# State inputs and rotation ahead of a strip's attention, scans between its steps, u projected first, and a new prologue order

## The chip, the cores and the metric

The kernel runs on the 8 cores of one Trainium2 chip. All cores run the same program on their own rows, with no exchange between them. A time is the device time in microseconds of the slowest core; what is reported is a median of several runs.

## What is computed

One encoder layer for a prompt of 4 x 4096 rows and samples of 32 x 64 rows, width 1024:

```python
def trunk_layer(x, attn, h0_re, h0_im, ...):
    q, k, v, u = jnp.split(x @ w_in, [512, 640, 768], axis=-1)      # 8 q heads, 2 kv heads of 64; u 512 wide
    a, new_k, new_v = attn(q, k, v)                 # own chunk of 64 and the two before it, sinks
    s, new_re, new_im = s5_mixer(u, h0_re, h0_im, ...)
    mix = jnp.concatenate([a, s], axis=-1) @ w_out
    h = layer_norm(DN_ALPHA * x + mix, ln1_g, ln1_b)
    g, up = jnp.split(h @ w_gate_up, 2, axis=-1)
    return layer_norm(DN_ALPHA * h + (silu(g) * up) @ w_down, ln2_g, ln2_b)

def s5_mixer(u, ...):
    # a complex diagonal recurrence h_t = a h_{t-1} + B u_t per group (16 channels, 64 states)
    y = Re(C h) + d_skip * u
    y = gelu(y)
    return y * sigmoid(y @ w_glu + b_glu)
```

`x` itself is a LayerNorm of the input. The layer also returns the last 128 rows of k and v and the last SSM states.

## The kernel before

**Work of a core.** Half a prompt: 2048 rows for which everything is computed, and before them 2048 rows (the history; zero for a first half) of which only the last SSM state and the last keys and values are needed. Then four samples, 256 rows. Rows go in strips of 512 (four tiles of 128): strips 0 to 3 are the history, 4 to 7 the main rows, strip 8 (`SAMP`) the samples, in two tiles. `NPREV` is 4, `NSTRIP` 9.

**SSM.** A strip is cut into chunks of 8 rows (`T`; 64 of them, `NC`). u is copied by 16 DMAs from row order into `Vo`, stacked by chunk (`stack_u`). TensorE (PE) makes from it each chunk's state input (`states`, L657, PSUM tile BIG). VectorE (DVE) turns these by the chunk's angle into a real recurrence: products with `cosT` and `sinT` (`rotate`, L1328), sums (L1172), a scan along the chunks (`scan_half`, L1345), and a turn back into `Hb` (`turn_half`). PE then makes y from two products: `Vo` by the table `Kst` (L747) and `Hb` by `Cmod` (L758); this is `ssm_out`, "the state output". DVE adds d_skip u (`y_skip`), ScalarE (ACT) applies gelu, PE multiplies by w_glu (`glu`, L773), ACT makes the sigmoids, and DVE multiplies into `catT` (`cat_ssm`, L1528). For the history only the final state is wanted: `history(0)` to `history(15)` on PE and DVE, then `history_end`. `conv_tables` makes `Kst`.

**Attention.** Per tile: scores into BIG, exponentials on ACT into `PT`, values (`pv`, L719), DVE's denominator and normalization (`norm`), and transposes (`attn_tr`) into `catT`. BIG is shared by scores and states.

**Mix and LayerNorm 1.** `mix(s-1, m)` (w_out by `catT`, L784) runs between the attention steps of strip s. DVE adds it to the residual in `xr` (`z1`, L1538), takes statistics (`ln1_stats`) and means (`ln1_means`, L1198). The normalized rows are transposed one strip later (`h`), as hT for the last stage, and stored from `hTb`. `xr` was made by POOL (GpSimd) from a second load of x (`residual`, L1663 to L1669: three operations on each of four tiles).

**LayerNorm 0.** DVE: `ln0_stats(s+2)` before and `ln0_means(s+2)` after `cat_ssm(s)`; POOL: the roots between them (`root`, L1637) and `ln0_apply` (L1654) into `xb`; PE transposes `xb` to `tT` for the projections of strip s+1 while strip s runs. A projection has ten column groups: u 0 to 3, q 4 to 7, k 8, v 9 (L574, L578, L581, L592; L603 gives k and v rows for the caches, `kvo`).

**What sets the order.** Each engine's program is written by hand, and semaphores order them. There is no scheduler. Each of an engine's instructions, also a DMA issue on POOL or on SyncE (SP), waits in its place in the row. PE's outputs that aren't in BIG go through two PSUM banks (`ACC`) in turn, as the list `ACC_SEQ` says: each needs ACT or DVE to have emptied the bank of the output two before. `TP_SEQ` does this for the transposes.

**POOL in strip s:** `ln0_apply(s+1)` (in strip 8: two PT memsets, L1763), the roots `ln1(s-1)`, weight casts by DMA (`cast`, each waits for one projection, by the table `CASTS`), `residual(s)`, the roots `ln0(s+2)`:

```python
CASTS = {4: ((2, (5, 0)), (3, (5, 2)), (4, (5, 3)), (5, (5, 8))), 5: ((8, (6, 4)), (9, (6, 7))),
         6: ((10, (7, 4)),)}
...
for k, key in CASTS.get(s, ()):
    cast(k, ("proj",) + key)
...
residual(s)
...
if s + 2 < NSTRIP:
    ln0(s + 2)
```

**SP in strip s:** `store_hT(s-2)`, `store_z1(s-1)`, loads of x for strip s+2, `load_xr(s)`, `stack_u(s+1)`. In strip 7 `store_cache_rows(0)`, which waits for `kvo` 1, stands ahead of `load_xr(7)`.

**Last stage.** After strip 8 an all-engine barrier, then `_ffn`: three passes over a third of the rows, gate and up by column blocks (L1904), down (L1916), LayerNorm 2. Its first matmuls (`ffn_early`, L801) stand already beside strip 8.

## Time and profile before

| | us |
|---|---|
| median of 3 runs | 1071.68 (1071.12 to 1072.07) |
| the profiled execution | 1072.43 |
| its span, slowest core (core 0) | 1070.8 |
| spans of the 8 cores | 1062.9 to 1070.8 |
| mean granted TensorE clock of the cores | 0.912 to 0.927 |
| busy, core 0: PE, DVE, ACT, POOL | 865.8, 543.8, 370.3, 347.7 |

The span goes from core 0's first to its last instruction; the time of the profiled execution is 1.6 longer. Times of rows count from the span's start. The prologue and the history last until the attention of strip 4; strips 4 to 8 follow, some 75 to 85 us each; the last stage fills the rest. A clock of 1.00 is the full 2.4 GHz.

### The profile page before, as it was taken

The numbers are of one execution on the slowest core, as the hardware profiler recorded it, in microseconds if no ns is written. First come the engines' busy times: TensorE is split into PE (matmuls) and PEld (weight loads), VectorE is DVE, ScalarE is ACT, GpSimd is POOL, SyncE is SP. The second block draws the span as 40 slices with busy tenths as digits, with TensorE's granted clock in tenths as the row PEclk, the third lists the DMA queues.
The fourth block names the chain that finished last, engine by engine and source line by source line (L and its number), as shares of the span: only waits on it lengthen the run. The fifth ranks groups of instructions, "written<-read, shape, count | busy, mean of one in ns | idle before, by whom it ended". The sixth has DMA issues, their size and how long they took to land. (4 is left out here: it accounts for less than half of the span.)

```text
span 1070.8 us, 20296 instructions; the slowest of 8 cores (1062.9 to 1070.8 us)
## 1 busy us (share of the span) xinstructions
PE 865.8 (81%) x7400; PEld 487.8 (46%) x7400; DVE 543.8 (51%) x967; ACT 370.3 (35%) x590; POOL 347.7 (32%) x303
## 2 busy tenths in 40 slices
PE   1547864776778778466759999999999999999997
PEld 1224533333434435433426555445665445666543
DVE  7987984564955856727322232452223363223355
ACT  5546342453556556344231231212122122113120
POOL 2569103083092171260400114331005142002243
PEclk9967896888879889887779999999999999999999
DMA  8745526904713503216649995118854324856021
GB/s 243 170 90 142 130 41 125 189 23 99 181 47 130 139 20 128 82 26 181 174 136 231 235 208 100 66 52 200 173 100 78 81 79 129 158 90 118 1 79 79
DMA packets 52592, 127.30 MB, mean 119 GB/s; under 512 B 9360, under 2 KB 25488, under 8 KB 52496
## 3 DMA queue, kind: packets, MB, share of 16 engines
q0 software_dynamic: 16592, 45.91, 26.7%
q1 hardware_dynamic: 35904, 80.09, 22.8%
q8 instruction: 62, 1.02, 0.4%
q14 instruction: 34, 0.28, 0.1%
HBM read 143.10 MB, written 30.10 MB: 162 GB/s over the span
## 5 line engine op out<-in xcount | busy, mean ns | idle before, releaser
L1904 PE MATMUL BIG<-d_hT,d_wgu 128*128 128x256 bf16 (+1 forms) x1376 | 233.6, 328 | 6.7 <-DVE d_actT L2007 6.7
L1904 PEld LDWEIGHTS BIG<-d_hT,d_wgu 128*128 128x128 bf16 x1376 | 135.6, 99 | 97.7 <-issue 8.7
L1916 PE MATMUL d_down<-d_wdn,d_actT 128*128 128x512 bf16 x792 | 171.4, 379 | 0.0
L2007 DVE TENSOR_TENSOR d_actT<-BIG,d_sgq 128x512 bf16<-128x512 f32 (+1 forms) x88 | 49.0, 558 | 170.3 <-PE BIG L1904 157.9
L1916 PEld LDWEIGHTS d_down<-d_wdn,d_actT 128*128 128x128 bf16 x792 | 77.5, 98 | 92.8
L1904 PE MATMUL ACC<-d_hT,d_wgu 128*128 128x256 bf16 (+1 forms) x688 | 118.0, 325 | 0.5 <-DVE d_actT L2007 0.5
L2032 POOL DMA_DIRECT2D d_wgu<-w_gate_up x62 | 33.2, 535 | 256.1 <-PE BIG L1904 177.3
L574 PE MATMUL ACC<-tT,w_inb 128*128 128x512 bf16 (+1 forms) x288 | 81.0, 439 | 26.2 <-DMA w_inb<-w_in 6.8
L1935 ACT ACTIVATE d_sgq<-BIG 128x512 bf16<-128x512 f32 (+1 forms) x88 | 43.1, 490 | 169.6 <-PE BIG L1904 161.7
L556 PE MATMUL TP<-identb,xb 128*128 128x128 bf16 x416 | 40.4, 259 | 75.4 <-ACT xb L921 38.6
L1904 PEld LDWEIGHTS ACC<-d_hT,d_wgu 128*128 128x128 bf16 x688 | 67.3, 98 | 44.8 <-issue 1.0
L784 PE MATMUL ACC<-w_outb,catT 128*128 128x512 bf16 x288 | 68.5, 394 | 6.9 <-DVE Atok L1510 4.4
L1947 ACT ACTIVATE d_z<-d_z,d_nmr,d_rstd 128x1024 f32<-128x1024 f32 x17 | 21.1, 1241 | 148.0 <-DVE d_nmr L1980 148.0
L556 PEld LDWEIGHTS TP<-identb,xb 128*128 128x128 bf16 x416 | 32.2, 117 | 80.6 <-issue 80.2
L950 ACT ACTIVATE tT<-TP,consts_t 128x512 bf16<-128x512 bf16 (+1 forms) x88 | 57.4, 744 | 25.6 <-PE TP L556 25.6
L2007 DVE TENSOR_TENSOR d_actT<-ACC,d_sgq 128x512 bf16<-128x512 f32 (+1 forms) x44 | 24.5, 558 | 77.4 <-PE ACC L1904 76.8
L574 PEld LDWEIGHTS ACC<-tT,w_inb 128*128 128x128 bf16 x288 | 30.3, 111 | 67.5 <-issue 51.4
L1968 DVE TENSOR_TENSOR d_z<-d_down,d_r1q 128x512 f32<-128x512 f32 x36 | 24.8, 688 | 57.4 <-PE d_down L1916 56.9
L1637 POOL TENSOR_TENSOR rstd<-rstd,mhalf 128x2 f32<-128x2 f32 x26 | 18.1, 702 | 107.6 <-DVE rstd L1193 107.6
L2060 POOL TENSOR_TENSOR d_yo<-d_z,d_G 128x1024 f32<-128x1024 f32 x17 | 40.0, 2353 | 30.5 <-ACT d_z L1947 30.5
L1935 ACT ACTIVATE d_sgq<-ACC 128x512 bf16<-128x512 f32 (+1 forms) x44 | 21.6, 490 | 81.7 <-PE ACC L1904 80.6
L2038 POOL TENSOR_TENSOR d_r1q<-d_r1q,d_B 128x1024 f32<-128x1024 f32 x18 | 46.2, 2583 | 7.7 <-DVE d_r1q L1959 7.6
(207 smaller groups left out, 1279.4 us busy)
## 6 DMA issues: line engine op xcount, KB each, us to landing
d_wgu<-w_gate_up POOLq DMA_DIRECT2D x66, 512.0 KB, 7.0
z_sc<-xr SPq DMA_DIRECT2D x18, 512.0 KB, 5.7
d_r1q<-z_sc SPq DMA_DIRECT2D x18, 512.0 KB, 11.6
xt<-xprev SPq DMA_DIRECT2D x16, 512.0 KB, 9.6
xt<-xmain SPq DMA_DIRECT2D x16, 512.0 KB, 6.9
xr<-xmain SPq DMA_DIRECT2D x16, 512.0 KB, 12.1
y_main<-d_yo SPq DMA_DIRECT2D x16, 512.0 KB, 2.6
wdn_bf<-w_down POOLq DMA_DIRECT2D x11, 512.0 KB, 9.5
```

The source lines that it names most:

```text
L556: ins = pe.transpose(out=bank[:, k2 * 512 + m * 128:k2 * 512 + (m + 1) * 128], in_=xb[:, m, kt * 128:(kt + 1) * 128], identity=identb[:])
L574: ins = pe.matmul(bank[:, 0:W], lhsT=w_inb[:, kt, c0:c0 + 128], rhs=tT[:, kt, 0:W], start=st, stop=sp_)
L784: ins = pe.matmul(out, lhsT=catT[:, kt, m * 128:(m + 1) * 128], rhs=w_outb[:, kt, h * 512:(h + 1) * 512], start=kt == 0, stop=kt == KT - 1)
L950: ins = act.activation(out=dst[:, kt, 0:WID[s]], in_=bank[:, k2 * 512:k2 * 512 + WID[s]], func=AF.Identity, scale=gcol[:, gi, kt:kt + 1], ...
L1904: ins = pe.matmul(gu_bank(u, g)[:, 0:cn], lhsT=wgu[b][:, kt, g * 128:(g + 1) * 128], rhs=hT[p % 2][:, kt, c0:c0 + cn], start=kt == 0, stop ...
L1916: ins = pe.matmul(dnb[h][:], lhsT=actT[:, j, n * 128:(n + 1) * 128], rhs=wdn[:, j, h * 512:(h + 1) * 512], start=j == 0, stop=j == NJ - 1)
L1935: act.activation(out=sgq[u % 2][:, 0:cn], in_=gu_bank(u, 0)[:, 0:cn], func=AF.Silu).then_inc(si, 1)
L1968: dv.tensor_tensor(out=z2[m][:, h * 512:(h + 1) * 512], in0=dnb[h][:], in1=r1q[n % 4][:, h * 512:(h + 1) * 512], op=ALU.add).then_inc(za, 1)
L2007: dv.tensor_tensor(out=actT[:, j, c0:c0 + cn], in0=gu_bank(u, 1)[:, 0:cn], in1=sgq[u % 2][:, 0:cn], op=ALU.mult).then_inc(am, 1)
L2032: pl.dma_start(out=wgu[b][:].rearrange("p a b -> p (a b)"), in_=dr["w_gu"][q % NJ]).then_inc(w_in[b], 16)
L2038: pl.tensor_tensor(out=r1q[n % 4][:], in0=r1q[n % 4][:], in1=B1[:], op=ALU.add).then_inc(r_b, 1)
L2060: pl.tensor_tensor(out=yo[m][:], in0=z2[m][:], in1=G2[:], op=ALU.mult).then_inc(y_m, 1)
```

## The change

No operation is added to or taken from the arithmetic. What moves:

- **PE, strips 5 to 8.** `states(s)` and `mix(s-1, 0)` now stand ahead of `attention(s)`, and all four transposes of `xb` inside it. After attention comes u of strip s+1 (groups 0 to 3), then the state output, then q, k and v beside the glu matmuls (`BESIDE_GLU`: 4, 5; 6; 7, 8, 9). `kvo` 1 follows the state output, `kvo` 0 and 2 follow group 9. `scores(s)` waits for the rotation of its own strip.
- **DVE, strips 5 to 8.** `rotate(s)` first, then `z1(s-1, 0)`, the rotation's sums, and then in turn: the next `z1`, a `norm`, LayerNorm 1 statistics, and half a scan or half a turn. For strip 8 `states_samp` is cut in two likewise.
- **u.** `Vo` is double. `stack_u(s)` waits for the state output of strip s-2 rather than s-1. The odd history strips stage u in `Vo[1]`.
- **hT.** `hTb` is gone: hT passes through `tT`, and x's evacuation to `tT` waits for that store.
- **Prologue.** Histories 0 and 1 stand between strip 3's transposes, the later ones earlier in the row, `conv_tables` in two halves. On DVE strip 5's statistics follow history 9, its means history 10. On POOL its roots and `ln0_apply(5)` stand ahead of the w_out loads and the PT memsets.
- **SP** loads x of strip s+2 without waiting for the states of strip s. `load_wgu` waits for `kvo` 2.
- **DMA scratch** for descriptors: 4096 bytes in place of 8192.

`CASTS`, and the places of `residual`, of the roots `ln0(s+2)` and of `store_cache_rows`, are as before.

```diff
--- before.py
+++ after.py
@@ -75,7 +75,8 @@
-U_GROUPS, Q_GROUPS, KV_GROUPS = [0, 1, 2, 3], [4, 5, 6, 7], [8, 9]
+U_GROUPS = [0, 1, 2, 3]
+BESIDE_GLU = ((4, 5), (6,), (7, 8, 9))
...
 for _s in range(5, NSTRIP):
+    ACC_SEQ += [(("mix", _s - 1, 0, h), "dve") for h in range(2)]
...
@@ -144,7 +146,7 @@
 def build_nc():
-    nc = bass.Bass("TRN2", target_bir_lowering=False, dynamic_dma_scratch_size=8192)
+    nc = bass.Bass("TRN2", target_bir_lowering=False, dynamic_dma_scratch_size=4096)
...
@@ -442,18 +451,18 @@
                 def stack_u(s):
 
                     wait_acc_free(sp, ("proj", s, 3))
-                    if s > NPREV:
-                        sp.wait_ge(acc_mm, ACC_AT[("ssm", s - 1, 3)] + 1)
-                    src = u2[s % 2][:] if is_out(s) else ust
+                    if s > NPREV + 1:
+                        sp.wait_ge(acc_mm, ACC_AT[("ssm", s - 2, 3)] + 1)
+                    src = u_rows(s)
...
@@ -491,7 +500,7 @@
                     if s + 2 < NSTRIP:
-                        sp.wait_ge(s_mm, s - NPREV + 1)
                         for m in range(TILES[s + 2]):
                             load_x(4 * (s + 2) + m)
...
                 def scores(s, m, b):
                     P = row0(s) + m
                     if m == 0:
-                        pe.wait_ge(s_fr, max(1, s - NPREV))
+                        pe.wait_ge(s_fr, s - NPREV + 1)
...
@@ -806,12 +815,15 @@
                     if s == NPREV:
                         proj(s + 1, FILL[0])
+                    else:
+                        states(s)
+                        mix(s - 1, 0)
                     scores(s, 0, 0)
                     scores(s, 0, 1)
                     for m in range(4):
-                        if s > NPREV:
-                            mix(s - 1, m)
-                        elif m > 0:
+                        if s > NPREV and m < 3:
+                            mix(s - 1, m + 1)
+                        elif s == NPREV and m > 0:
                             proj(s + 1, FILL[m])
...
@@ -827,7 +839,8 @@
                     if NPREV < s < SAMP:
-                        transposes("x", s + 1, (1, 2))
+                        transposes("x", s + 1, (1, 2, 3))
+                        attn_tr(s, 3)
...
@@ -847,30 +860,33 @@
-                transposes("x", 3)
+                transposes("x", 3, (0, 1))
+                history(0)
+                transposes("x", 3, (2,))
+                history(1)
+                transposes("x", 3, (3,))
                 for n in range(4):
                     proj(3, (n,))
-                    if n > 0:
-                        history(n - 1)
+                    history(2 + n)
                 proj(3, (4, 5))
-                history(3)
                 transposes("x", 4, (0, 1))
-                history(4)
+                history(6)
...
+                proj(4, (0, 1))
+                history(8)
+                for n in (2, 3):
                     proj(4, (n,))
                     history(7 + n)
-                conv_tables()
+                conv_tables(range(4))
                 history(11)
-                for n in range(4, 8):
+                conv_tables(range(4, 8))
+                history(12)
+                for n in range(4, 7):
                     proj(4, (n,))
-                    history(8 + n)
-                proj(4, (8, 9))
+                    history(9 + n)
+                proj(4, (7, 8, 9))
...
@@ -881,27 +897,22 @@
                 for s in range(NPREV + 1, NSTRIP):
                     attention(s)
-                    states(s, (0,))
                     if s + 1 < NSTRIP:
-                        transposes("x", s + 1, (3,))
-                    states(s, (1, 2, 3))
-                    if s + 1 < NSTRIP:
-                        attn_tr(s, 3)
-                        kv_out(s + 1, kvo_first(s + 1))
-                        proj(s + 1, Q_GROUPS + KV_GROUPS)
-                        kv_out(s + 1, kvo_last(s + 1))
-                        proj(s + 1, U_GROUPS[:1])
+                        proj(s + 1, U_GROUPS)
                     else:
                         transposes("h", s - 1)
                     ssm_out(s)
+                    if s + 1 < NSTRIP:
+                        kv_out(s + 1, kvo_first(s + 1))
                     for half in range(2):
                         if s + 1 < NSTRIP:
-                            proj(s + 1, U_GROUPS[1 + half:2 + half])
+                            proj(s + 1, BESIDE_GLU[half])
                         else:
                             ffn_early(0, half)
                         glu(s, half)
                     if s + 1 < NSTRIP:
-                        proj(s + 1, U_GROUPS[3:])
+                        proj(s + 1, BESIDE_GLU[2])
+                        kv_out(s + 1, kvo_last(s + 1))
...
                 def ev_tT(kind, s, groups=range(4)):
-                            wait_acc_written(act, ("proj", s - 1, {4: 9, 5: 7}.get(s - 1, 5 if s == NPREV else 3)))
+                            wait_acc_written(act, last_proj(s - 1))
+                        if s > NPREV + 2:
+                            act.wait_ge(hT_o, 16 * (s - NPREV - 2))
...
@@ -1140,26 +1150,27 @@
-                        ev_kvo(kvo_first(s + 1))
-                        ev_proj(s + 1, 4)
                         ln1(s - 1, (0, 1))
-                        ev_proj(s + 1, 5)
-                        ev_proj(s + 1, 6)
+                        ev_proj(s + 1, 0)
+                        ev_proj(s + 1, 1)
                         ln1(s - 1, (2, 3))
-                        for n in (7, 8, 9):
-                            ev_proj(s + 1, n)
-                        ev_kvo(kvo_last(s + 1))
-                        ev_proj(s + 1, 0)
+                        ev_proj(s + 1, 2)
+                        ev_proj(s + 1, 3)
                     else:
                         ln1(s - 1, range(4))
                         ev_tT("h", s - 1)
                     gelus(s)
+                    if s + 1 < NSTRIP:
+                        ev_kvo(kvo_first(s + 1))
...
                 def rotate(s):
-                    if s > NPREV + 1:
-                        dv.wait_ge(hT_o, 16 * (s - NPREV - 1))
+                    if s > NPREV:
+                        dv.wait_ge(cat_d, 4 * (s - NPREV))
...
                                 own.did(ins)
+
+                def rotate_sums(s):
+
                     own.settle()
...
@@ -1564,9 +1582,13 @@
                 for h in range(16):
                     history(h)
+                    if h == 9:
+                        ln0_stats(5)
+                    if h == 10:
+                        ln0_means(5)
                 history_end()
-                ln0(5)
                 rotate(4)
+                rotate_sums(4)
...
@@ -1586,23 +1608,31 @@
                 for s in range(NPREV + 1, NSTRIP):
+                    if s < SAMP:
+                        rotate(s)
+                    else:
+                        states_samp()
+                    z1(s - 1, 0)
+                    if s < SAMP:
+                        rotate_sums(s)
                     for m in range(4):
-                        if s > NPREV:
-                            z1(s - 1, m)
+                        if m < 3:
+                            z1(s - 1, m + 1)
                         if m < TILES[s]:
                             norm(s, m)
-                        if s > NPREV and m % 2 == 1:
-                            ln1_stats(s - 1, m - 1)
-                    if s > NPREV:
-                        ln1_means(s - 1)
+                        if m % 2 == 0:
+                            ln1_stats(s - 1, m)
+                        if m == 3:
+                            ln1_means(s - 1)
+                        if s < SAMP:
+                            if m % 2 == 0:
+                                scan_half(m // 2)
+                            else:
+                                turn_half(s, m // 2)
                     if s < SAMP:
-                        rotate(s)
-                        for half in range(2):
-                            scan_half(half)
-                            turn_half(s, half)
                         carry(s)
                     else:
-                        states_samp()
+                        recur_samp()
...
@@ -1629,7 +1659,7 @@
                 def load_wgu(b):
 
-                    wait_acc_written(pl, ("proj", SAMP, 3))
+                    wait_acc_written(pl, ("kvo", 2))
@@ -1738,20 +1768,19 @@
                 ln0_apply(4)
                 expand_c(1)
                 cast(0, ("proj", 3, 5))
-                cast(1, ("proj", 4, 1))
                 pl.wait_ge(g_cm, 2)
                 pl.dma_start(out=w_glub[:], in_=dr["w_glu"].rearrange("(k p) c -> p k c", p=128)).then_inc(wo_in, 16)
+                cast(1, ("proj", 4, 1))
+                ln0(5)
+                ln0_apply(5)
                 wait_acc_written(pl, ("kmm", 7))
                 pl.wait_ge(hh_end, 2)
                 for h in range(2):
                     pl.dma_start(out=w_outb[:, 4 * h:4 * h + 4, :], in_=w_out_v[:, 4 * h:4 * h + 4, :]).then_inc(wo_in, 16)
-                ln0(5)
-                pl.wait_ge(ln0_rs, 12)
                 for i in range(2):
                     for b, rows, cols in ((0, slice(0, 64), slice(64, 128)), (1, slice(64, 128), slice(0, 64))):
                         pl.memset(PT[i][rows, b, :, :, cols], 0.0).then_inc(pz0, 1)
                         pl.wait_ge(pz0, 2 * i + b + 1)
-                ln0_apply(5)
```

The order of the instructions at three places, as matmul or vector rows with the engine's line, what it writes and reads, the tile's shape and the count. PE, from the end of strip 5's state output to strip 6's first scores, before (L574 are the last three projections of strip 6, u 1 to 3; L773 the glu of strip 5, L700 scores, L784 mix):

```order
L758 MATMUL ACC<-Hb,Cmod 32x64 x64
L574 MATMUL ACC<-tT,w_inb 128x512 x8
L773 MATMUL ACC<-yg,w_glub 128x512 x8
L574 MATMUL ACC<-tT,w_inb 128x512 x8
L773 MATMUL ACC<-yg,w_glub 128x512 x8
L574 MATMUL ACC<-tT,w_inb 128x512 x8
L700 MATMUL BIG<-qT,kT 128x512 x4
L784 MATMUL ACC<-w_outb,catT 128x512 x16
```

After, at the same place (L586 to L600 are the projections, L782 the glu, L665 the states of strip 6, L793 its first mix, L709 scores):

```order
L767 MATMUL ACC<-Hb,Cmod 32x64 x64
L586 MATMUL ACC<-tT,w_inb 128x512 x16
L782 MATMUL ACC<-yg,w_glub 128x512 x8
L586 MATMUL ACC<-tT,w_inb 128x512 x8
L782 MATMUL ACC<-yg,w_glub 128x512 x8
L586 MATMUL ACC<-tT,w_inb 128x512 x8
L589 MATMUL ACC<-tT,w_inb 128x512 x8
L600 MATMUL ACC<-w_inb,tT 128x128 x32
L665 MATMUL BIG<-Vo,Wst 128x64 x64
L793 MATMUL ACC<-w_outb,catT 128x512 x16
L709 MATMUL BIG<-qT,kT 128x512 x4
L793 MATMUL ACC<-w_outb,catT 128x512 x16
```

Before, groups 4 to 9 and 0 stood ahead of the output. Now u stands there; group 4 of strip 6 comes behind the output, group 7 behind the last glu, and strip 6 begins with its states and a mix.

DVE, the start of strip 6, before (L1528 ends strip 5, L1198 are the means of strip 7, L1538 the residual adds, L1172 to L1510 a normalization):

```order
L1528 TENSOR_TENSOR catT<-yg,sg 128x512 x4
L1198 SCALAR_TENSOR_TENSOR nmr<-mv,rstd 128x2 x2
L1538 TENSOR_TENSOR xr<-ACC,xr 128x512 x2
L1172 TENSOR_TENSOR den<-ACC,consts_t 128x4 x2
L1505 RECIPROCAL den<-den 128x8
L1510 TENSOR_TENSOR Atok<-ACC,den 128x4x64 x2
L1538 TENSOR_TENSOR xr<-ACC,xr 128x512 x2
```

After (L1335 and L1339 are the rotation's copies and products, L1183 its sums; L1359 is the first scan):

```order
L1546 TENSOR_TENSOR catT<-yg,sg 128x512 x4
L1209 SCALAR_TENSOR_TENSOR nmr<-mv,rstd 128x2 x2
L1335 COPY M<-Hc 128x16 x2
L1339 TENSOR_TENSOR M<-BIG,cosT 128x16x64 x2
L1339 TENSOR_TENSOR G<-BIG,sinT 128x16x64 x2
L1556 TENSOR_TENSOR xr<-ACC,xr 128x512 x2
L1183 TENSOR_TENSOR M<-M,G 128x16x64 x2
L1556 TENSOR_TENSOR xr<-ACC,xr 128x512 x2
L1183 TENSOR_TENSOR den<-ACC,consts_t 128x4 x2
L1523 RECIPROCAL den<-den 128x8
L1528 TENSOR_TENSOR Atok<-ACC,den 128x4x64 x2
```

The rotation has moved from behind all four normalizations to the first place behind the means of strip 7.

PE, end of the turn of strip 7 (its rows are half as wide, since they project strip 8), before; the first row is `kvo` 1:

```order
L657 MATMUL BIG<-Vo,Wst 128x64 x48
L735 MATMUL TP<-identb,Atok 128x128 x4
L603 MATMUL ACC<-w_inb,tT 128x256 x8
L578 MATMUL ACC<-tT,w_inb 128x256 x32
L581 MATMUL ACC<-tT,w_inb 128x256 x8
L592 MATMUL ACC<-w_inb,tT 128x128 x16
L603 MATMUL ACC<-w_inb,tT 128x256 x8
L574 MATMUL ACC<-tT,w_inb 128x256 x8
L747 MATMUL ACC<-Vo,Kst 32x128 x28
```

After, with `kvo` 1 as the second row here and `kvo` 2 as the last but one:

```order
L767 MATMUL ACC<-Hb,Cmod 32x64 x64
L611 MATMUL ACC<-w_inb,tT 128x256 x8
L586 MATMUL ACC<-tT,w_inb 128x256 x16
L782 MATMUL ACC<-yg,w_glub 128x512 x8
L586 MATMUL ACC<-tT,w_inb 128x256 x8
L782 MATMUL ACC<-yg,w_glub 128x512 x8
L586 MATMUL ACC<-tT,w_inb 128x256 x8
L589 MATMUL ACC<-tT,w_inb 128x256 x8
L600 MATMUL ACC<-w_inb,tT 128x128 x16
L611 MATMUL ACC<-w_inb,tT 128x256 x8
L665 MATMUL BIG<-Vo,Wst 128x32 x64
```

`kvo` 1 now stands behind the whole state output of strip 7 (its last row is the first one shown), and `kvo` 2 behind everything else of the strip.

## Rows read from the trace of the kernel before

**Rows 1.** Busy us (instructions) by stretch: stretch, us, PE, PEld, DVE, ACT, POOL; PEclk, DMA share, GB/s
```profile
212.30:222.20 9.90, 5.93 (x387) 5.44 (x386) 5.82 (x11) 3.65 (x5) 5.80 (x3) 0.76 0.16 33
...
314.70:390.10 75.40, 58.47 (x801) 32.96 (x800) 50.63 (x88) 41.71 (x67) 31.35 (x22) 0.89 0.33 99
...
549.00:1070.00 521.00, 508.61 (x2856) 280.34 (x2856) 183.42 (x295) 108.81 (x170) 130.09 (x116) 0.99 0.55 122
```

**Rows 2.** Waits between 217 and 540 us: who waited, for whom; total us, times, longest
```profile
DVE nmr L1198 <- POOL rstd L1637: 24.7, 9, 7.9
```

**Rows 3.** Timeline of PE, prologue: start, us, instruction; in brackets the idle time before, releaser
```profile
174.05 1.86 PE L556 MATMUL TP<-identb,xb 128*128 128x128 bf16 x16 [21.98 <-POOL xb L1654]
```

**Rows 4.** Timeline of DVE, prologue (same columns)
```profile
100.81 1.13 DVE L1198 SCALAR_TENSOR_TENSOR nmr<-mv,rstd 128x2 f32<-128x2 f32 x1 [0.50 <-POOL rstd L1637]
...
106.87 1.42 DVE L1360 TENSOR_TENSOR M<-BIG,a_T 128x256 f32<-128x256 f32 x4 [4.93 <-PE BIG L675]
...
154.46 0.43 DVE L1172 TENSOR_TENSOR ht<-a_Rh,a_p 128x16 f32<-128x16 f32 x4
...
166.40 0.48 DVE L1324 COPY M<-Hc 128x16 f32<-128x16 f32 x2
180.75 2.35 DVE L1328 TENSOR_TENSOR M<-BIG,cosT 128x1024 f32<-128x1024 f32 x2 [13.86 <-PE BIG L657]
```

**Rows 5.** Timeline of DVE, strips 5 and 6
```profile
243.49 0.16 DVE L1198 SCALAR_TENSOR_TENSOR nmr<-mv,rstd 128x2 f32<-128x2 f32 x1 [7.93 <-POOL rstd L1637]
...
331.19 0.16 DVE L1172 TENSOR_TENSOR den<-ACC,consts_t 128x4 f32<-128x4 f32 x1 [0.30 <-PE ACC L726]
...
332.50 0.68 DVE L1186 BATCH_NORM_STATS2 stats<-xr 128x6 f32<-128x512 f32 x1
...
336.23 0.68 DVE L1538 TENSOR_TENSOR xr<-ACC,xr 128x512 f32<-128x512 f32 x1
...
350.50 2.35 DVE L1328 TENSOR_TENSOR M<-BIG,cosT 128x1024 f32<-128x1024 f32 x2
...
355.22 2.36 DVE L1172 TENSOR_TENSOR M<-M,G 128x1024 f32<-128x1024 f32 x2
357.68 2.37 DVE L1345 TENSOR_TENSOR_SCAN G<-rho,M 128x520 f32<-128x520 f32 x2
360.16 1.31 DVE L1172 TENSOR_TENSOR M<-G,cosT 128x520 f32<-128x520 f32 x2
```

**Rows 6.** Timeline of PE, strips 6 and 8
```profile
377.90 3.54 PE L574 MATMUL ACC<-tT,w_inb 128*128 128x512 bf16 x8
...
388.31 1.89 PE L574 MATMUL ACC<-tT,w_inb 128*128 128x512 bf16 x8
...
474.83 0.27 PE L719 MATMUL ACC<-vc,PT 128*64 128x65 bf16 x2
...
519.89 3.57 PE L801 MATMUL BIG<-d_hT,d_wgu 128*128 128x512 bf16 x8
```

**Rows 7.** Timeline of POOL, strips 5 and 8
```profile
294.98 1.20 POOL L1663 TENSOR_SCALAR xr<-xr,rstd,nmr 128x1024 f32<-128x1024 f32 x1 [13.84 <-DMA xr<-xmain]
...
320.38 1.38 POOL L1637 TENSOR_TENSOR rstd<-rstd,mhalf 128x2 f32<-128x2 f32 x2
...
472.34 1.16 POOL L1763 MEMSET PT<- 64x512 bf16 x2
```

**Rows 8.** Timeline of SP's queue, strip 7
```profile
462.60 10.06 SPq L450 DMA_DIRECT2D Vo<-u  x16
```

**Rows 9.** DMA issues, whole run, last row 425 to 450 us: KB each, median us to landing
```profile
d_wgu<-w_gate_up POOLq DMA_DIRECT2D x66, 512.0 KB, 7.0
z_sc<-xr SPq DMA_DIRECT2D x18, 512.0 KB, 5.7
...
xr<-xmain SPq DMA_DIRECT2D x4, 512.0 KB, 5.9
```

**Rows 10.** The page's costliest groups: line, xcount; busy, mean ns; idle before, releaser
```profile
L2032 POOL DMA_DIRECT2D d_wgu<-w_gate_up x62 | 33.2, 535 | 256.1 <-PE BIG L1904 177.3
```

88 lines of the change are left out of this document (46 added, 42 removed).

## The prediction

> **What bounds the kernel now.** The profiled execution of before took 1072.43 us (span 1070.8 on its slowest core, core 0); the median of the three runs is 1071.68, so a result against the profile is lowered by 0.75 us. I read the busy table by stage first, then the waits, then each engine's order of time around the waits that the change touches.
>
> From 549 us to the end TensorE (PE) is busy 508.6 of 521 us at a clock of 0.99 [rows 1]. The change leaves that stage alone, so what counts is when it starts, that is, when PE begins its early matmuls, at 519.89 [rows 6]. Ahead of it no engine is full: in strip 6 (314.7 to 390.1) PE is busy 58.5 of 75.4 us, VectorE (DVE) 50.6, GpSimd (POOL) 31.4 [rows 1]. The strips are bound by a loop of waits. Two are to be seen: DVE waits for the LayerNorm root on POOL (24.7 us over 9 times [rows 2]), since that root stands behind the residual work; and PE sits idle 21.98 us at 174 us, until POOL has normalized strip 5 [rows 3].
>
> **Prologue.** DVE's 16 history steps run from 106.87 to 154.46; history_end and the statistics of strip 5 fill the time to 166.40; then DVE waits for strip 4's states and rotates at 180.75 [rows 4]. In the changed order the first two history steps don't wait for strip 3's projections. DVE is free for them at 101.9 (the second mean at 100.81 lasts 1.13 [rows 4]), so the steps start at 102.1, 4.8 earlier. Strip 5's statistics, 6.4 us, and its means, 0.6, now stand among the steps, where PE's and POOL's work waits for nothing longer. The steps end at 102.1 + 46.3 + 7.0 = 155.4, history_end's 4.2 (4 of the 11.9 us up to 166.40) gives 159.6. PE has strip 5's rows from POOL long before; its transposes are now held by ScalarE (ACT), busy till about 158 with strip 4's last work, so states end near 162.4. DVE rotates at 162.6 rather than 180.75: **18.1 us gained**. Bounds: 16, if history and transposes meet worse, 20, if ACT does not hold them. The second u buffer ends an earlier wait of PE; DVE's chain to 101.9 doesn't pass through it, so it is worth nothing by itself.
>
> **Strip 5 begins.** PE would reach it 18.1 earlier, at 217.4. But DVE's first work there now is the rotation, queued behind the means of strip 6. These waited for POOL until 243.49 [rows 5] and end at 245.2; shifted, DVE is free at 227.1, and with two copies its rotation starts at R5 = 227.3.
>
> **What a strip costs now.** I follow DVE from a rotation start R through its new order, durations from [rows 5]. Four products read PSUM, 4.65 (350.50 to 355.22 less the gap); first residual add 1.35; sums 2.4, to R+8.4. Scores may only start at R+4.65, after which PE is slow, so mix 1 ends at R+10.8; second add to 11.6; values and the first normalization (1.4 from its second denominator at 331.19 to 332.50) to 13.9. Then LayerNorm statistics 3.3 (3.7 in [rows 5], from 332.50 to 336.23, with a slow last step), scan 2.5, add and normalization with PE's values between them 3.5, turn 4.1 (0.1 more than its three pairs), add and normalization 3.4, statistics 3.3, scan 2.5, normalization 1.4: R+37.9. Means 0.4 and the second turn 4.1 set the states ready at R+42.4. PE can't project u before the last normalization and the transposes behind it: start R+38.6; 9.0 us for four groups (7.3 at full clock and 1.7 more for a slow start, as 3.54 against 1.89 at 377.90 [rows 6]): R+47.7. The state output takes 10, the 9.9 of strip 4, where nothing stood in its way [rows 1]; bounds 8 and 12. Then q 5.4, gate 2.05, wait 1.25, q 1.9, gate 2.1, q, k, v 5.7: next strip ready at **R+76.1**, against 75.4 in strip 6 before. DVE's work has been moved out of one wait into another stretch; the strip itself gains nothing. T6 = 227.3 + 76.1 = 303.4 (314.7 before: 11.3 of the 18.1 left).
>
> **POOL's queue, which the change leaves as it was.** In strip 5 it holds, in this order, two weight casts that wait for projections 4 and 7 of strip 6, then residual(5), then the roots of strip 7. Before, those projections were done before the states were ready: residual(5) started at 294.98 after a DMA wait, ran to 320.4, and the roots, which release DVE, came at 320.38 [rows 7]. Now projection 7 is nearly the last work of the strip: 299.5 (T6 less 3.9). Residual takes 25.4, so it ends at 325.0, with roots and means 326.7. DVE's rotation of strip 6 stands behind those means: **R6 = 327.0**, 21.3 after the 305.7 at which states are ready. PE, too, waits behind it, as scores need the rotation's reads.
>
> In strip 6 the single cast waits for projection 4 of strip 7, after the state output: R6 + 57.7 + 3.5. I add 2 us, since hT of strip 4 now passes through tT and its store must land before x overwrites it. The nearest row has 5.7 us for half that size [rows 9], so 11.4 for 1024 KB, of which about 9 are hidden; bounds 0 and 5. So residual(6) starts at R6+63.4, ends at +88.8, one root and means give **R7 = R6 + 89.9 = 416.9**, 8.5 behind its states. The page "DMA: Bandwidth & Descriptors" of the Trainium skill, section on the anatomy of a GpSimd DMA, fits 2.0 us plus bytes over 436 GB/s: an estimate of 4.4 us for this store, which would be wholly hidden and make the result 4 us less; its fit is for another queue.
>
> **Strip 7 and SyncE (SP).** On SP four cache-row stores wait for kvo 1, ahead of the four xr loads and the 16 copies of strip 8's u. Before, kvo 1 was the first thing after attention, and held up neither; the u copies, at 462.60 [rows 8], waited for the state output. Now kvo 1 stands behind the state output and ACT's gelus: 416.9 + 2 + 38.6 + 5.5 (half-width u) + 10 + 2 = 475.0. The four stores take 2.6 (about 0.63 each, as 16 copies take 10.06 [rows 8]) and a landing 5.9 [rows 9]; that puts residual(7) at 483.5, its end at 508.9 (472.2 before), then the PT memset [rows 7] and two exponentials: values of strip 8 start at 511.5, against 474.83 [rows 6], **36.7 late**. The u copies, 10 us [rows 8], make states(8) at most 4 us late, beside this wait.
>
> From there to the early matmuls before took 45.1 us (474.83 to 519.89 [rows 6]). Now mix 1 (5.0) and the states with the rotation's first part (4.9) are already done, while one statistics group (3.0) stands in between: 38.2. The early matmuls start at 511.5 + 38.2 = 549.7, 29.8 later. 1072.43 + 29.8 - 0.75 = **1101.5 us**.
>
> **The descriptor scratch** is halved for all of POOL's DMAs. Before, an expert-weight load is issued in 535 ns and its idle time ends with PE [rows 10]; nothing there shows a full ring. I price it at 0; the other end is a load that can't start before the last has landed (rival D). By the same page (sections on terms and on the swizzle) a descriptor has 16 bytes and a 128-partition load of 1 MiB emits 9 per engine and side; as an estimate 4096 bytes hold 256, so it too says 0.
>
> **Rivals.**
> A, the other side: both queue waits are covered. It decides at residual(5): if that ends by T6 + 2.3, DVE's rotation is not held; it must then start 21.3 us sooner, and likewise residual(6) by 8.5 and the PT memset by 12.5. For it: POOL is busy only 31.4 of 75.4 us [rows 1]. Against it: each queue is in order and the awaited projection stands late in PE's row. Gain back 42.3: 1059, faster.
> B: POOL binds as I say, but DVE's chain is shorter or PE's clock stays high, 4 to 6 us in each of three strips: 1084 to 1089. For it: I added a slow start to each u projection.
> C: the interleaved DVE chain is longer, as each scan and turn now keeps PSUM banks from PE: 4 us in three strips, 1113.5. For it: PE's bank turns each wait for DVE.
> D: the smaller ring lets a weight load start only when the last has landed, each 7.0 us [rows 9]. On average that would do (521 / 66 = 7.9 us of PE's time a load [rows 1, 9]), but loads bunch where gate and up run; at 2 us lost on each, 66 times 2, above 1200.
>
> **How the numbers follow.** Forecast 0.68 (own range 1092 to 1110), B 0.10, C 0.08, A 0.10, D 0.04. The prologue's bounds (2 each way), three state outputs (2 each) and the store (3) don't all add: 10 to 12 each way. Leaving out A and D holds 86 in 100, so the range is 1083 to 1114. Faster by over 0.2% (what a measurement of this kernel can tell from no change): A, and a little of mixtures of A and B, 0.12; within 0.2%: 0.02; slower: 0.86.
>
> **What would show it.** Right: PE's 22 us idle at 174 is gone and strip 4 rotates near 163; POOL's first residual instruction of strip 5 starts right after a cast's issue and that after q and k projections; DVE has one idle of some 15 to 20 us ended by POOL's rstd ahead of strip 6's rotation, a smaller one ahead of strip 7's; PE's attention stretch is longer, its state output shorter than 14 us; the values of strip 8 start near 511. Wrong: rotations that follow the states within 3 us (A), u projections at full clock (B), attention over 43 us from rotation to states ready (C), weight loads in the last stage that start later than PE frees them (D).

## The result and the profile after

| | median us | against before, 95% |
|---|---|---|
| before, run beside it | 1071.88 | 1 |
| changed | 1118.67 (1117.07 to 1122.70, 4 runs) | 1.0435 (1.0399 to 1.0471) |

The change costs 46.8 us. The forecast was 1101.5, with a range of 1083 to 1114: the sign and the waits that it named were right, several of its terms were too small, and the time lies outside the range. In some executions of every kernel one die or both run at a lower granted clock and take longer; the medians in this document are over all executions, the ratios over the others alone, so runs are compared below by their ratios (0.1% is 1.1 us). The profiled execution of the changed kernel took 1122.70; its slowest core was core 4, no longer core 0. The page of that core has:

```profile
span 1120.8 us, 20294 instructions; the slowest of 8 cores (1111.1 to 1120.8 us)
...
PEclk9868988887877887887677999999999999999999
```

All further rows are of core 0 (span 1112.3), like those of before. Busy time by stretch, with the columns of [rows 1]: the state output of strip 4, strip 6, and the last stage.

```profile
194.90:207.50 12.60, 6.20 (x385) 5.83 (x386) 5.71 (x10) 3.76 (x5) 8.40 (x5) 0.64 0.38 66
308.80:412.40 103.60, 65.59 (x798) 36.46 (x801) 50.74 (x87) 42.45 (x66) 45.32 (x27) 0.73 0.25 74
590.00:1110.00 520.00, 505.38 (x2807) 280.14 (x2856) 183.53 (x295) 109.37 (x172) 129.90 (x116) 0.99 0.56 121
```

The last stage is as before. Strip 6, now counted from its states to those of strip 7, takes 103.6 us for the work that took 75.4 from scores to scores, at a clock of 0.73 in place of 0.89. The waits between 217 and 590 us say on what. Each row has who waited, for whom, then total us, times and longest:

```profile
POOL wdn_bf L1655 <- PE ACC L586: 65.5, 3, 27.0
...
DVE nmr L1209 <- POOL rstd L1667: 45.7, 7, 27.8
...
PE BIG L709 <- DVE G L1339: 41.3, 3, 22.8
```

This is one chain, read from the top. POOL stands with a weight cast until PE has projected q (L586). DVE stands for POOL's root, 45.7 us where [rows 2] has 24.7. And PE's scores stand for DVE's rotation. DVE's timeline has it at the start of each strip (compare [rows 4, 5]):

```profile
163.98 2.35 DVE L1339 TENSOR_TENSOR M<-BIG,cosT 128x1024 f32<-128x1024 f32 x2 [3.18 <-PE BIG L665]
...
226.92 0.76 DVE L1209 SCALAR_TENSOR_TENSOR nmr<-mv,rstd 128x2 f32<-128x2 f32 x1 [0.87 <-POOL rstd L1667]
227.60 2.42 DVE L1335 COPY M<-Hc 128x16 f32<-128x16 f32 x2
229.91 2.34 DVE L1339 TENSOR_TENSOR M<-BIG,cosT 128x1024 f32<-128x1024 f32 x2
...
331.71 0.16 DVE L1209 SCALAR_TENSOR_TENSOR nmr<-mv,rstd 128x2 f32<-128x2 f32 x1 [27.78 <-POOL rstd L1667]
...
332.70 2.35 DVE L1339 TENSOR_TENSOR M<-BIG,cosT 128x1024 f32<-128x1024 f32 x2
...
424.77 2.35 DVE L1339 TENSOR_TENSOR M<-BIG,cosT 128x1024 f32<-128x1024 f32 x2
```

And POOL's, which names the cause (compare [rows 7]):

```profile
293.32 0.60 POOL L1655 DMA_DIRECT2D wdn_bf<-w_down  x1 [27.03 <-PE ACC L586]
305.49 0.52 POOL L1655 DMA_DIRECT2D wdn_bf<-w_down  x1 [11.57 <-PE ACC L586]
306.04 1.20 POOL L1693 TENSOR_SCALAR xr<-xr,rstd,nmr 128x1024 f32<-128x1024 f32 x1
...
330.88 1.38 POOL L1667 TENSOR_TENSOR rstd<-rstd,mhalf 128x2 f32<-128x2 f32 x2
...
397.48 0.62 POOL L1655 DMA_DIRECT2D wdn_bf<-w_down  x1 [26.86 <-PE ACC L586]
...
491.26 1.19 POOL L1693 TENSOR_SCALAR xr<-xr,rstd,nmr 128x1024 f32<-128x1024 f32 x1 [28.42 <-DMA xr<-xmain]
```

Residual(5) starts behind the second cast, and the root that DVE needs comes 25 us later. In strip 7 SP's row does the same: the cache rows wait for `kvo` 1, and residual(7) waits for the `xr` loads that stand behind them (SP's row, compare [rows 8]).

```profile
484.45 0.52 SPq L477 DMA_DIRECT2D kwin_s<-kvo  x1
...
487.03 1.92 SPq L449 DMA_DIRECT2D xr<-xmain  x4
489.10 10.65 SPq L459 DMA_DIRECT2D Vo<-u  x16
```

PE, with rows for those of [rows 6]: the state output of strip 5, the first values and the output of strip 8, and the first early matmuls.

```profile
279.91 0.68 PE L756 MATMUL ACC<-Vo,Kst 128*32 128x128 bf16 x32
280.39 0.42 PE L767 MATMUL ACC<-Hb,Cmod 128*32 128x64 bf16 x27
283.62 0.49 PE L767 MATMUL ACC<-Hb,Cmod 128*32 128x64 bf16 x37 [2.81 <-issue]
283.97 0.68 PE L756 MATMUL ACC<-Vo,Kst 128*32 128x128 bf16 x32
284.45 0.68 PE L767 MATMUL ACC<-Hb,Cmod 128*32 128x64 bf16 x58
287.37 0.29 PE L767 MATMUL ACC<-Hb,Cmod 128*32 128x64 bf16 x6 [2.24 <-issue]
...
519.08 0.27 PE L728 MATMUL ACC<-vc,PT 128*64 128x65 bf16 x2
...
555.57 0.56 PE L767 MATMUL ACC<-Hb,Cmod 128*32 128x32 bf16 x47 [5.10 <-issue]
...
561.59 0.30 PE L767 MATMUL ACC<-Hb,Cmod 128*32 128x32 bf16 x16 [4.57 <-issue]
...
563.36 2.79 PE L810 MATMUL BIG<-d_hT,d_wgu 128*128 128x512 bf16 x7 [0.48 <-issue]
```

Inside the output PE stands for stretches that no semaphore of the kernel ends ("issue"). From the end of the first to the start of the second PE does 37, 32 and 58 matmuls, 127 with as many weight loads. In strip 8 the two stands take 9.7 us. Before, one took 3.72 there, and a wait for DVE another 3.78:

```profile
512.09 0.69 PE L758 MATMUL ACC<-Hb,Cmod 128*32 128x32 bf16 x64 [3.78 <-DVE Hb L1480]
...
518.50 0.30 PE L758 MATMUL ACC<-Hb,Cmod 128*32 128x32 bf16 x16 [3.72 <-issue]
```

What ends such a stand is in the DMA record. The page's part on DMA queues has a kind "instruction", and its queue q8 moves packets of 16384 bytes, three during an output. The queues in the stand of 5.10 us in strip 8 of the changed kernel (packets, MB, share):

```profile
q1 hardware_dynamic: 848, 1.14, 63.4%
...
q8 instruction: 1, 0.02, 2.4%
```

On all eight cores, before and after, 146 "issue" stands of over 0.5 us lie in the five outputs. In every one the last packet of q8 has landed 1.1 to 1.6 us before PE goes on. So PE stands until its next instructions have been fetched.

### The profile page after: what moved, and what is told of

Its sections match the earlier page's. It is cut to its first block and busy times, and to the rows that moved or that the text cites. A ratio compares the mean times of both kernels' runs of the same rounds, so it can differ in the third digit from the quotient of the medians.

```text
span 1120.8 us, 20294 instructions; the slowest of 8 cores (1111.1 to 1120.8 us)
## 1 busy us (share of the span) xinstructions
PE 879.1 (78%) x7400; PEld 490.3 (44%) x7400; DVE 538.4 (48%) x967; ACT 371.7 (33%) x590; POOL 359.3 (32%) x303
## 5 line engine op out<-in xcount | busy, mean ns | idle before, releaser
L564 PE MATMUL TP<-identb,xb 128*128 128x128 bf16 x416 | 39.5, 257 | 61.5 <-ACT xb L932 39.9
L1933 PEld LDWEIGHTS ACC<-d_hT,d_wgu 128*128 128x128 bf16 x688 | 67.3, 98 | 44.8 <-issue 1.0
L793 PE MATMUL ACC<-w_outb,catT 128*128 128x512 bf16 x288 | 78.0, 433 | 4.5 <-DVE Atok L1528 3.1
L962 ACT ACTIVATE tT<-TP,consts_t 128x512 bf16<-128x512 bf16 (+1 forms) x112 | 74.0, 749 | 11.6 <-PE TP L564 11.6
L1667 POOL TENSOR_TENSOR rstd<-rstd,mhalf 128x2 f32<-128x2 f32 x26 | 21.7, 837 | 122.8 <-DVE rstd L1204 122.8
L1684 POOL TENSOR_SCALAR xb<-xt,rstd,nmr 128x1024 bf16<-128x1024 f32 x22 | 43.8, 1997 | 51.7 <-PE TP L564 49.2
L709 PE MATMUL BIG<-qT,kT 64*128 64x512 bf16 x68 | 12.4, 434 | 52.5 <-DVE G L1339 44.1
L793 PEld LDWEIGHTS ACC<-w_outb,catT 128*128 128x128 bf16 x288 | 30.5, 110 | 47.6 <-issue 25.0
```

The lines of the kernel that those rows point to most:

```text
L564: ins = pe.transpose(out=bank[:, k2 * 512 + m * 128:k2 * 512 + (m + 1) * 128], in_=xb[:, m, kt * 128:(kt + 1) * 128], identity=identb[:])
L793: ins = pe.matmul(out, lhsT=catT[:, kt, m * 128:(m + 1) * 128], rhs=w_outb[:, kt, h * 512:(h + 1) * 512], start=kt == 0, stop=kt == KT - 1)
L962: ins = act.activation(out=dst[:, kt, 0:WID[s]], in_=bank[:, k2 * 512:k2 * 512 + WID[s]], func=AF.Identity, scale=gcol[:, gi, kt:kt + 1], ...
L1667: pl.tensor_tensor(out=buf[:, n:n + 2], in0=buf[:, n:n + 2], in1=mhalf[:].broadcast_to([128, 2]), op=ALU.pow).then_inc(rs, 1)
L1684: pl.tensor_scalar(out=xb[:, m, :], in0=x_tile(t)[0][:], scalar1=rstd0[:, t:t + 1], scalar2=nmr0[:, t:t + 1], op0=ALU.mult, op1=ALU.add).t ...
L1933: ins = pe.matmul(gu_bank(u, g)[:, 0:cn], lhsT=wgu[b][:, kt, g * 128:(g + 1) * 128], rhs=hT[p % 2][:, kt, c0:c0 + cn], start=kt == 0, stop ...
```

## The experiments

Theory: POOL's and SP's rows, left as they were, wait for projections that are now late, and hold the rotation that PE needs. Rivals: the DVE chain or the clock by themselves; the new order of strips costs time even without these waits. Each ratio is to the kernel before, run beside it. The changed kernel stands at 1.0435.

| run | median us | ratio, 95% |
|---|---|---|
| casts_early | 1091.84 | 1.0200 (1.0144 to 1.0255) |
| casts_early_cache_late | 1080.12 | 1.0081 (1.0055 to 1.0107) |
| prologue_only | 1058.25 | 0.9865 (0.9847 to 0.9882) |
| strips_only | 1135.89 | 1.0586 (1.0536 to 1.0636) |
| u_copies_after_output | 1086.73 | 1.0125 (1.0097 to 1.0153) |
| u_copies_after_memset | 1082.69 | 1.0103 (1.0081 to 1.0126) |
| prologue_memset | 1053.27 | 0.9815 (0.9795 to 0.9834) |
| prologue_memset_roots | 1043.68 | 0.9732 (0.9718 to 0.9747) |
| casts_behind_residual | 1073.86 | 1.0013 (0.9993 to 1.0034) |
| casts_behind_memset | 1072.79 | 1.0006 (0.9989 to 1.0023) |
| quiet_output (one execution) | 1109.22 | |
| scratch_4096 | 1072.49 | 1.0005 (0.9993 to 1.0016) |
| changed_all_roots | 1067.79 | 0.9948 (0.9922 to 0.9974) |
| prologue_all_roots | 1045.35 | 0.9754 (0.9703 to 0.9805) |
| prologue_roots_casts_behind | 1045.42 | 0.9747 (0.9721 to 0.9772) |

### The two queues

**casts_early**, against the changed kernel:

```diff
-  5: ((8, (6, 4)), (9, (6, 7))), 6: ((10, (7, 4)),)
+  5: ((8, (6, 0)), (9, (6, 2))), 6: ((10, (7, 0)),)
```

> The changed kernel, with one table altered: POOL's weight casts of strip 5 wait for u groups 0 and 2 of strip 6 in place of groups 4 and 7, the cast of strip 6 for u group 0 of strip 7. Theory (POOL's row holds the rotation: casts, then residual, then the root that DVE waits for): residual(5) starts near 280, once its x has landed, and its root comes near 307; DVE rotates strip 6 at about 309.5 rather than 332.7 (core 0), strip 7 at about 390 rather than 424.8. All behind shifts by 35: about 1084 us. Rival 1 (the strips' cost is DVE's own longer chain and the slower TensorE clock, the POOL wait only fills time that would be lost anyway): under 5 us, above 1113. Rival 2 (the x loads of residual(5) and (6) become the next bound, since load_xr waits for the stores of z1): half of the gain, about 1100.

Three keys in a table give back 2.35% (1.0435 to 1.0200), about 25 us; 35 were expected. POOL's root is in time, so Rival 1 is out, but the rotation now waits for PE:

```profile
309.51 0.22 DVE L1209 SCALAR_TENSOR_TENSOR nmr<-mv,rstd 128x2 f32<-128x2 f32 x2
315.61 2.35 DVE L1339 TENSOR_TENSOR M<-BIG,cosT 128x1024 f32<-128x1024 f32 x2 [5.65 <-PE BIG L665]
```

DVE is ready at the forecast 309.5; the states come 5.65 us later. The stands in strip 5's output are a part of it: 10.2 us here, 5.1 in the changed kernel. Why they grew is taken up below.

**casts_early_cache_late**, on top of it:

```diff
-                    if s == SAMP - 1:
-                        store_cache_rows(0)
                     load_xr(s)
...
                     if s == SAMP - 1:
+                        store_cache_rows(0)
                         store_cache_rows(1)
```

> As the run before, and on SP's queue the four cache-row stores that wait for kvo 1 stand behind load_xr(7) and stack_u(8). Theory (these stores hold residual(7), whose end opens the PT memset and strip 8's second exponentials): residual(7) starts some 10 us or more sooner against strip 7's rotation, values of strip 8 start about 46 us after strip 7's last state turn (468.0 to 519.1 is 51 in the changed kernel); 9 us less than the run before, about 1075. Rival (the stacked u of strip 8, 16 copies of 10 us, lands too late by itself: states(8) waited 6 us for it): 4 us or less. Neither theory sees it clearly below the kernel before, 1072.

1.19% less (1.0200 to 1.0081), about 12 us, more than the 9 expected: SP's wait is real too, and its gain comes on top of POOL's.

### The two halves of the change

**prologue_only** is the kernel before with the changed order of histories, `conv_tables` and strip 5's LayerNorm (without the second buffer for u). **strips_only** is the changed kernel with the prologue of before.

> The kernel before with the changed prologue alone: histories 0 and 1 between strip 3's transposes, split conv_tables, strip 5's LayerNorm statistics beside the history steps on DVE and its roots and application ahead on POOL. My prediction's term: 18.1 us gained at rotate(4), 16.8 measured in the changed kernel on core 0 (180.8 to 164.0). Theory (the strips are one chain in which nothing is due at a fixed time): the whole gain arrives, 1055. Rival (something later, a weight load or a transfer, is due by itself, or the missing second stage for u takes part of it): 1060 to 1068.

> The changed kernel with the prologue of before (order of histories, conv_tables and strip 5's LayerNorm on PE, DVE and POOL). Theory (terms add): the strips' new order costs what the total lost plus the prologue's gain, 1118.7 + 16.8, about 1135. Rival (the prologue's gain was already lost in a wait of the new strip order at strip 5, where the rotation stands behind residual(4) and its root): 1119 to 1125.

The prologue gains 1.35% (14.6 us), the strips cost 5.86%; 1.0586 times 0.9865 is 1.0443, and 1.0435 was measured. The two parts add, to within the intervals. The prologue alone, a part of the change, is faster than the kernel before. That it gave 14.6 us, and not the 16.8 of core 0, is no loss on the way: over the eight cores strip 4's rotation starts at 179.8 us on average before, at 165.6 in the changed kernel and at 165.4 in prologue_only, 14.2 and 14.4 earlier.

### PE's gaps in the state output

**u_copies_after_output** puts the wait for `("ssm", s - 1, 3)` back into `stack_u`. **u_copies_after_memset** adds POOL's PT memsets ahead of residual(7).

> As casts_early_cache_late (1080.1), and the 16 copies of u of strip s+1 wait again for the state output of strip s, as in the kernel before. In casts_early_cache_late SP issues them at 364.8 to 378.7, beside the state output (364 to 377), and in that output PE stands for stretches that the profile ends with issue (42 us over all strips on core 7, about 17 on core 0 of the kernel before, where the copies came after it). Theory 1 (the copies hold back the fetching of PE's instructions): these gaps fall to 15 to 22 us and each output is 4 to 8 us shorter; the copies then land about 14 us behind the output's end, just ahead of the next states; 1066 to 1072. Rival 1 (the gaps come with the output itself, whose 774 short instructions follow u's projection without a pause, whatever the queues carry): gaps stay at about 40, and late u copies cost up to 3 us a strip, 1078 to 1088.

> As u_copies_after_output, and POOL's two PT memsets for strip 8 stand ahead of residual(7), not behind it. Theory (the values of strip 8 wait for the memsets, which wait for residual(7)): they start 6 us sooner, 5 to 6 us less than u_copies_after_output. Rival (something else of strip 8 is as late, its copied u or the LayerNorm of strip 7): 2 us or less.

Theory 1 fell for the copies: with them out of the output, the gaps over the five outputs still sum to 39.5 to 44.8 us on the eight cores (38.1 to 50.9 in casts_early_cache_late), and the run is not faster (1.0125 against 1.0081, with intervals that just meet). The memsets bring 2 to 4 us here, and the two intervals overlap.

But the u copies are small. **casts_behind_residual** tests the 512 KB casts, which casts_early had moved to just ahead of the output. It is the changed kernel with the cache rows late, the keys of before, and this:

```diff
-                    for k, key in CASTS.get(s, ()):
-                        cast(k, ("proj",) + key)
+                    if s == NPREV:
+                        for k, key in CASTS.get(s, ()):
+                            cast(k, ("proj",) + key)
...
                     if s + 2 < NSTRIP:
                         ln0(s + 2)
+                    if s > NPREV:
+                        for k, key in CASTS.get(s, ()):
+                            cast(k, ("proj",) + key)
```

> The changed kernel with the cache rows late (as in casts_early_cache_late) and the casts of strips 5 and 6 with their own keys again, but behind residual(s) and the roots in POOL's row. Theory 1 (bulk transfers lengthen PE's gaps inside the state output): the gaps of strips 5 and 6, 6.5 and 5.2 us for the first of each on core 0 of casts_early_cache_late, fall to the 3 to 4 of the changed kernel, where no cast ran ahead of them; 1075 against 1080.1. Rival 1 (the gaps come from the row of PE itself): gaps of 5 to 7 stay and the time is within 2 us of 1080.

Casts and gaps in casts_early_cache_late, strips 5 and 6 (POOL's issues, then PE's gaps):

```profile
275.84 0.60 POOL L1654 DMA_DIRECT2D wdn_bf<-w_down  x1 [7.10 <-PE ACC L581]
280.35 0.52 POOL L1654 DMA_DIRECT2D wdn_bf<-w_down  x1 [3.92 <-PE ACC L581]
...
359.01 0.62 POOL L1654 DMA_DIRECT2D wdn_bf<-w_down  x1 [6.68 <-DVE Hb L1425]
```

```profile
289.84 0.69 PE L766 MATMUL ACC<-Hb,Cmod 128*32 128x64 bf16 x37 [6.46 <-issue]
...
372.06 0.35 PE L755 MATMUL ACC<-Vo,Kst 128*32 128x128 bf16 x7 [5.22 <-issue]
```

The same gaps in casts_behind_residual, where the casts go out at 304 and 384:

```profile
286.78 0.53 PE L766 MATMUL ACC<-Hb,Cmod 128*32 128x64 bf16 x37 [3.45 <-issue]
...
365.83 0.35 PE L755 MATMUL ACC<-Vo,Kst 128*32 128x128 bf16 x7 [2.20 <-issue]
```

Each first gap is 3.0 us shorter, and the run 0.7% faster (1.0081 to 1.0013): a 512 KB cast that runs into the output lengthens PE's stand. All eight cores agree. The first gap of strip 5 falls from 6.2 to 7.0 us to 2.8 to 4.8, and that of strip 6 from 4.1 to 7.6 to 2.2 to 3.0. **quiet_output** takes every load out of the output. It is casts_behind_residual with the wait of u_copies_after_output and this:

```diff
                 def load_xr(s):
+                    if s > NPREV:
+                        sp.wait_ge(acc_mm, ACC_AT[("ssm", s, 3)] + 1)
```

> As casts_behind_residual, and in strips 5 to 8 both the x loads for the residual and the u copies wait for the state output of their strip, so that no load, copy or cast is issued during it. The time means little, since the residual work then starts some 20 us later. Read are PE's gaps inside the outputs of strips 5 to 7. Theory 1 (transfers hold back the fetching of instructions): their sum per strip falls from 6 to 11 us to under 3. Rival 1 (fetching is slower than 774 short instructions are done, with no need of any transfer): 5 us or more a strip stay.

```profile
285.28 0.46 PE L768 MATMUL ACC<-Hb,Cmod 128*32 128x64 bf16 x37 [2.35 <-issue]
289.29 0.29 PE L768 MATMUL ACC<-Hb,Cmod 128*32 128x64 bf16 x6 [2.61 <-issue]
...
376.79 0.23 PE L768 MATMUL ACC<-Hb,Cmod 128*32 128x64 bf16 x6 [2.35 <-issue]
380.28 0.27 PE L757 MATMUL ACC<-Vo,Kst 128*32 128x128 bf16 x7 [1.69 <-issue]
385.59 0.72 PE L768 MATMUL ACC<-Hb,Cmod 128*32 128x64 bf16 x40 [3.83 <-issue]
```

5.0 us in strip 5 and 7.9 in strip 6 remain with nothing beside them but the instruction packets themselves; on average over the cores it is 4.3, 5.3 and 4.4 in strips 5 to 7, where casts_behind_residual has 5.2, 4.1 and 6.1. So neither theory holds alone: a part of the gap belongs to PE's own row of short instructions, and bulk transfers add to it. The strongest case is strip 8. There core 0 of quiet_output moves 0.05 MB beside the output and the changed kernel 3.72 MB, most of it the store of hT and its loads for the last stage. The stands of quiet_output in strip 8:

```profile
538.81 0.55 PE L768 MATMUL ACC<-Hb,Cmod 128*32 128x32 bf16 x47 [0.92 <-issue]
...
543.18 0.30 PE L768 MATMUL ACC<-Hb,Cmod 128*32 128x32 bf16 x16 [2.92 <-issue]
```

The two stands sum to 3.0 to 4.6 us on the eight cores, against 7.7 to 12.4 in the changed kernel. The packets show where the time goes: in strip 8 of the changed kernel the first one starts, on average over the cores, 2.4 us after PE has stopped; in quiet_output it starts 1.2 us before.

### What the new order of strips is worth by itself

**casts_behind_memset** adds the memsets to casts_behind_residual, **prologue_memset** to prologue_only.

> As casts_behind_residual, and the two PT memsets ahead of residual(7): the changed order of strips with all three of its queue waits gone. By u_copies_after_memset against u_copies_after_output (4.0 less) 1070 to 1076. If it lies at 1071 or above, the new order of the strips is worth nothing against the old one even without these waits, since it holds the prologue's 14.6 us; if my sum of a strip (76.1 us against 75.4) were right, it would come out at 1054 to 1060.

> As prologue_only (1058.25), and the two PT memsets ahead of residual(7). In the kernel before ACT's second exponential of strip 8 waited 8.1 us for the memset and PE 6.2 us for ACT. Theory: 6 us less, 1052. Rival (the stretch is given back at strip 8's states or z1): 1056 to 1058.

> As prologue_memset, and in strips 5 and 6 POOL takes the LayerNorm roots of strip s+2 ahead of the residual work of the fourth tile, 6.2 us sooner. In prologue_only DVE waits 17.7 us over 9 times for these roots, up to 6.8 each, ahead of the first residual add of the next strip. Theory (DVE's first add is due then and PE's next steps wait for it): 5 us in each of two strips, 1041 to 1044. Rival (PE's first mix and scores run meanwhile and the add is early enough): under 2 us, 1050 to 1052.

**prologue_memset_roots** holds the order of before. It takes the prologue, the memsets and this:

```diff
                     for m in range(TILES[s]):
+                        if m == 3 and NPREV < s and s + 2 < NSTRIP:
+                            ln0(s + 2)
```

In this order the memsets bring 5.0 us (0.9865 to 0.9815) and the roots 9.6 (to 0.9732), each about as expected. In the new order the memsets bring nothing that can be told (1.0013 to 1.0006), where 4.0 were expected. DVE's waits for POOL's roots between 217 and 540 us, core 0, in prologue_only and then in prologue_memset_roots:

```profile
DVE nmr L1201 <- POOL rstd L1643: 20.0, 10, 6.9
```

```profile
DVE nmr L1201 <- POOL rstd L1643: 7.8, 10, 1.4
```

With the three queue waits gone, the new order of strips (casts_behind_memset, 1.0006) still loses to the old one with the same prologue and memsets (prologue_memset, 0.9815) by 1.9%. **changed_all_roots** and **prologue_roots_casts_behind** have in common the prologue, the memsets, the casts behind the residual work and the roots ahead of the fourth tile in strips 4 to 6. What still differs is the rest of the change as a whole: the order of the strips on PE, DVE and ACT, with the double `Vo`, hT through `tT` and SP's row that go with it.

> As casts_behind_memset (1072.8), and in strips 4 to 6 POOL takes the roots of strip s+2 ahead of the fourth tile of the residual work. In strip 5 of casts_behind_memset DVE's rotation starts at 231.2 on core 0, though the states are ready at 222 and DVE's last product of strip 4 is done near 226; PE's scores and its second mix wait behind the rotation. Theory (DVE's row ahead of the rotation is bound by the root, as I forecast for strip 5): 2 to 3 us less at strip 5 and nothing later, since the roots of strips 5 and 6 are no longer late; about 1070. Rival (DVE's row is bound by its own products into catT, which run slowly beside POOL): 1 us or less.

> As prologue_memset_roots (1043.7), with the roots ahead of the fourth tile in strip 4 also. There DVE waits 1.4 and 0.85 us for them: theory 2 us less, 1041.7; rival 0, as DVE's two small operations then only move and PE's second mix is late by its own.

> As prologue_all_roots, with the casts of strips 5 and 6 behind the residual work instead of just ahead of the state output. Theory (a cast that runs at the start of a state output adds about 3 us to PE's first gap in it, as casts_early_cache_late against casts_behind_residual showed): the first gaps of strips 5 and 6 are 2 to 3 us with the casts ahead and fall by 1 us or so each, 1 to 3 us less in all. Rival (with the old order PE waits there for DVE anyway, which gives its instruction queue the time): nothing.

They stand at 0.9948 and 0.9747: 2.0%, 21 to 22 us for the new strips, the queue waits apart. The roots gave 6 us (1.0006 to 0.9948) against the 2 to 3 expected. In the old order, roots in strip 4 and casts behind give nothing that can be told. With the casts behind, the first gaps did fall by about 1 us each, on average over the cores (1.8 to 0.7 in strip 5, 2.7 to 1.9 in strip 6), and the time did not move: there PE waits for DVE anyway. Busy time and clock of the two, first changed_all_roots, then prologue_roots_casts_behind:

```profile
230.00:300.00 70.00, 49.53 (x633) 25.03 (x632) 44.17 (x88) 33.16 (x53) 30.21 (x19) 0.80 0.43 114
300.00:375.00 75.00, 56.43 (x772) 30.73 (x771) 46.43 (x85) 37.73 (x60) 29.24 (x19) 0.86 0.38 107
```

```profile
230.00:300.00 70.00, 52.34 (x763) 28.77 (x764) 52.36 (x94) 35.64 (x58) 24.95 (x17) 0.95 0.30 102
300.00:375.00 75.00, 60.02 (x842) 33.76 (x842) 50.68 (x92) 44.73 (x72) 35.38 (x24) 0.93 0.35 108
```

In the same stretches the old order gets 130 and 70 more matmuls done. From the start of strip 4's output to the first early matmul it takes 291.9 us (195.1 to 487.0), the new one 314.2 (198.4 to 512.6). The five outputs are 15 us shorter in the new order (60.8 against 75.7 in sum); the stretches between them are 37 us longer (253.4 against 216.2). In the old order DVE rotates and scans while PE projects q, k and v. In the new one the rotation can only start when these are done, and PE then has little but one mix until the rotation has read BIG. How much of the 37 us is that lost overlap and how much the clock, no run tells apart.

**scratch_4096** is the kernel before with the smaller scratch.

> The kernel before with the descriptor scratch of 4096 bytes in place of 8192 alone. My prediction priced it at 0: within 0.2% of 1072. Rival D of the prediction (weight loads that wait for one another): over 100 us slower. The trace of the changed kernel, with 7.0 us to landing as before, speaks for 0.

1.0005: nothing, as the prediction's term said, and Rival D is out.

## Why the prediction was wrong

The two queue waits were where the prediction had them. What failed are sizes in its sum. On core 0 the early matmuls came at 563.36, 13.7 us after the 549.7 forecast: 2.6 by the start of strip 5's rotation, 2.8 in the strip that followed, 0.3 in residual(5) and the root, 2.2 in strip 6, 0.3 less in strip 7, and 6.1 in strip 8. The term that failed most is the last, "38.2".

**Prologue, 18.1 us.** Right in kind, too large: rotate(4) at 163.98 on core 0, 16.8 earlier, for ACT's transposes held the states until 162 (PE waits 4.21 us for them, until 160.21). Over the eight cores it is 14.2, and 14.6 us is what the prologue gave by itself.

**Rotation of strip 5 at 227.3.** The place in DVE's row and the root ahead of it were right (second mean at 226.92). The step that failed here is "with two copies": I took 0.2 us for them, though [rows 4] has 0.48. They took 2.42, beside POOL's normalization into `xb`, and the products began at 229.91: 2.6 us late.

**A strip of 76.1 us.** 78.9 from 229.9 to the states of strip 6 at 308.8. u began at R+39.8 (38.6 forecast), took 9.2 (9.0), the output 10.5 (10). What followed took 19.5 instead of 18.4: eight projection matmuls took 2.26 us in place of 1.89, and the granted clock from 290 to 308.8 us was 0.77. In all 2.8 us. That the output took about 10 us was luck in its reason. The prediction reads the 9.9 of strip 4 as a row "where nothing stood in its way", but PE is busy for 5.93 of it [rows 1], and 3.77 are two such stands. The outputs of strips 5 to 7 held 5.05, 4.64 and 4.26 us of them.

**POOL's row.** The mechanism held as put: residual(5) starts right behind the cast, at 306.04 where the awaited projection was forecast for 299.5, and the rotation follows at 332.7 against 327.0. The later strips add 2.2 in strip 6 and nothing in strip 7: R7 424.8 against 416.9, values of strip 8 519.1 against 511.5. I gave 2 us to the store of hT. It landed in a median of 4.9 us; issued at 359.59, it was down before ACT overwrote `tT` at 365.95, which waited for PE. So it was hidden, as the Trainium skill's fit made it (page "DMA: Bandwidth & Descriptors", section on the anatomy of a GpSimd DMA, 4.4 us by estimate); u came 1.5 us later after the rotation than in strip 5 (41.3 against 39.8) for another reason, perhaps the transposes of h, which strip 5 doesn't have; no run tests that.

**Strip 8, "38.2".** 44.3. This is the largest single miss, and the step that failed is that the sum put PE's stands in the last output at nothing new. The credit of 6.9 us came true: up to the output it is 3.3 less (29.6 against 32.9), and in the output DVE's wait of 3.78 is gone. But the stands grew from 3.72 to 9.67, 5.95 us, so the output took 14.2 instead of 12.1. Two things made them grow. Before, one packet of instructions came while PE waited for DVE (it started at 509.96, the wait ended at 512.09), so that stand was hidden. And each packet now comes late beside the bulk transfers, as quiet_output shows with 0.92 and 2.92 us where they are gone (one execution, in which the rest of SP's row is later as well).

**Which core.** Core 0 ends 11.7 later than it should (span 1112.3 against 1100.6), but the slowest core of the profiled execution is core 4, at 1120.8. Which core is slowest changes from one execution to the next: in the other three it is 7, 2 and 7, and it lies 2.3, 7.6 and 2.0 us above core 0. By the medians of the four, core 0 has 1112.6 and the slowest core 1116.8, so some 4 us of the miss come from following core 0, which in the profile of before was itself the slowest: there strip 4's rotation and the early matmuls came 1.9 and 5.2 us later than on core 4.

**The range** took bounds for three state outputs. It had none for the last one, for slowed small operations, or for another core being the slowest, and the three fell on the same side. **Rival A**, with both waits covered, was far off at 1059: casts_behind_memset covers them and stands at 1072.8. Its price rested on strips whose every step is in time, and on the full 18.1. **Rival C** was there in small part: from the rotation to u it was 39.8 against 38.6, 1.2 of its 4 us. **Rivals B and D** were not: u took 9.2 us against 9.0, and scratch_4096 cost nothing.

## To carry to other kernels

When one engine's work is reordered, read every other in-order row for waits keyed to what moved: three keys of a table and four small stores held 38 of the 47 us here (1.0435 to 1.0081). The other part is the new strips themselves, which cost 2% even with the queues in order; the new prologue hides that in the total. A part of a change that loses can win: take the halves apart before giving up on it. The best version here keeps the old order of strips, takes the new prologue, and moves two small things on POOL forward: 1043.7 us, 0.9732 (0.9718 to 0.9747).

## What was not expected of the hardware

**Gaps every 127 matmuls.** A dense row of short matmuls and weight loads (387 of each in 6 us of work) is interrupted for 0.5 to 8 us at a time, 127 pairs apart, less if PE has just waited and more beside 512 KB transfers. PE goes on 1.1 to 1.6 us after a packet of 16384 bytes has landed on the queue of kind "instruction". The Trainium skill (page "Runtime: NRT & Kernel Launch", section "Instruction fetch mechanics") describes a refill in blocks of 256 instructions by a DMA queue of the engine's own, with a cost that is mostly hidden. The trace agrees on the block and the queue: the packets have 16384 bytes, and 127 matmuls and 127 loads are 254, to which waits and the like come. The cost was not hidden here: the stands of over 0.5 us that "issue" ended in the five outputs of core 0 sum to 17.6 us before and 30.0 after.

**Small DVE operations beside POOL.** A 128x16 fp32 copy takes 0.17 us alone and up to 1.27 beside POOL's normalization into `xb`, whose operations take 1.18 each; a bf16 product into `catT` 0.43 alone and up to 2.58 beside the residual work, whose longer operations take 2.35. Each is slowed by about one POOL operation at most. The rotation's products, which read PSUM, took 1.21 to 1.23 throughout, beside POOL or not. The Trainium skill (page "SBUF — State Buffer", section on who interferes with whom) has the port pair that the two engines share as the only place where they contend, and as an exclusive lock; the delays in the trace agree with that. In changed_all_roots, where the roots are earlier, the delay only moved: its two means took 2.37 us in place of the copies.
